# Two ends of the opening: splitting the memory out of PSUM, loading x and ctx later, and awaiting the modulated activations piece by piece

## The edit

In the lead, ScalarE writes the high part of the transposed memory from PSUM, scaled by the norm's weight per partition, and VectorE forms the low part from PSUM in one operation; the copy in SBUF between them is gone. Each group of four 128-column blocks takes four instructions of 128 columns on each of the two engines, where it took one of 512 on ScalarE and two on VectorE. The fifth raw weight piece is no longer held until the memory has landed. x and the first half of ctx are asked for after the third high group is made. In the modulation ScalarE runs one step, and the low parts two steps, behind the modulated groups; the steps that are left run on inside "lanes0". TensorE enters "lanes0" with the first low group and awaits the next one before each round of pieces.

```diff
@@ -436,9 +436,6 @@
                 sp.wait_ge(ring_used, lanes_from + RING)
             src = g.w[2 * j * P:(2 * j + 2) * P, bass.ds(g.col(i, c, g.body), CHUNK)]
-            if k == RING:
-
-                sp.wait_ge(mem_loaded, 32)
             sp.dma_start(raw_of(k), src.rearrange("(k p) n -> p k n", p=P)).then_inc(raw_landed[raw_slot(k)], 16)
         def stream_in(sp, g):
@@ -734,6 +731,7 @@
                 pool.dma_start(mem_sb[:, k, :], t["mem_2"][0, k * P:(k + 1) * P, :]).then_inc(mem_loaded, 16)
             for tile, row, n, src in row_dmas:
                 pool.dma_start(rowpack[row:row + n, tile, :], src).then_inc(rows_loaded, 16)
+            pool.wait_ge(turn_hi, 3)
             for k in range(XT):
                 pool.dma_start(x_sb[:, k, :], t["x"][0, k * P:(k + 1) * P, :]).then_inc(x_loaded, 16)
             pool.dma_start(ctx_in[:], t["ctx"][0, 0:P, :]).then_inc(ctx_loaded[0], 16)
@@ -2465,27 +2463,53 @@
                 nc.scalar.activation(cols[:, n * P:n * P + w], psum[:, 5 + n // 4, (n % 4) * P:(n % 4) * P + w],
                                      ACT.Copy).then_inc(first_act, 1)
+        MEM_W = COL["norm_mem_w_2"]
+
         def lead_act(act):
             yield
-            yield
-            for k in range(XT):
-                yield from turn_act_steps(act, k, mem_hi[:, k])
+            for n in range(4 * XT):
+                yield
+                k, g = divmod(n, 4)
+                act.wait_ge(turn_T, n + 1)
+                for b in range(4):
+                    kt = 4 * g + b
+                    ins = nc.scalar.activation(mem_hi[:, k, kt, :], psum[:, 4 + g, b * P:(b + 1) * P], ACT.Copy,
+                                               scale=cols[:, MEM_W + kt:MEM_W + kt + 1])
+                ins.then_inc(turn_hi, 1)
         def lead_dve(dve, link):
             yield
             yield
             dve.wait_ge(first_act, 3)
-            for k in range(XT):
-                yield from turn_dve_steps(dve, link, k, mem_hi[:, k], mem_lo[:, k], col_of("norm_mem_w_2"), None)
+            for n in range(4 * XT):
+                yield
+                k, g = divmod(n, 4)
+                dve.wait_ge(turn_hi, n + 1)
+                for b in range(4):
+                    kt = 4 * g + b
+                    ins = nc.vector.scalar_tensor_tensor(mem_lo[:, k, kt, :], psum[:, 4 + g, b * P:(b + 1) * P],
+                                                         cols[:, MEM_W + kt:MEM_W + kt + 1], mem_hi[:, k, kt, :].bitcast(F32),
+                                                         ALU.mult, ALU.subtract)
+                ins.then_inc(turn_lo, 1)
+            dve.sem_inc(turn_tmp, 4 * XT)
         def lead_pe(pe):
             yield
-            for k in range(XT):
-                if k == 0:
-                    pe.wait_ge(mem_loaded, 32)
-                    pe.sem_inc(turn_src, XT)
-                turn_pe(pe, k, mem_sb[:, k, :])
-                for _ in range(5):
+            pe.wait_ge(mem_loaded, 32)
+            pe.sem_inc(turn_src, XT)
+            for n in range(4 * XT):
+                k, g = divmod(n, 4)
+                if k:
+
+                    pe.wait_ge(turn_lo, g + 1)
+                for b in range(4):
+                    kt = 4 * g + b
+                    mm = nc.tensor.transpose(psum[:, 4 + g, b * P:(b + 1) * P], mem_sb[:, k, kt * P:(kt + 1) * P], ident[:])
+                mm.then_inc(turn_T, 1)
+                if n == 3:
+                    for _ in range(3):
+                        yield
+                if n >= 3:
                     yield
         XT_TILES = [(x_sb[:, 0, :], 0, [(x_loaded, 32)]), (x_sb[:, 1, :], 0, [(x_loaded, 32)]),
@@ -2576,22 +2602,19 @@
             mod_dve(dve, link, 0)
             dve.wait_ge(xt_copied, 16)
             yield
-
-            def low(n):
-                k2 = slice(2 * n, 2 * n + 2)
-                dve.wait_ge(xt_hi, n + 1)
-                nc.vector.tensor_tensor(a4_lo[:, :, k2, :], xn_T[:, :, k2, :], a4_hi[:, :, k2, :].bitcast(F32), ALU.subtract).then_inc(xt_lo, 1)
-
-            for n in range(8):
-                for kt in (2 * n, 2 * n + 1):
-                    for j in range(2):
-                        part = xn_T[:, 2 * j:2 * j + 2, kt, :]
-                        ins = nc.vector.tensor_scalar(part, part, mod_a[:, j, kt:kt + 1], mod_b[:, j, kt:kt + 1], ALU.mult, ALU.add)
-                ins.then_inc(xt_h, 1)
-                if n:
-                    low(n - 1)
-                yield
-            low(7)
+            for n in range(10):
+                if n < 8:
+                    for kt in (2 * n, 2 * n + 1):
+                        for j in range(2):
+                            part = xn_T[:, 2 * j:2 * j + 2, kt, :]
+                            ins = nc.vector.tensor_scalar(part, part, mod_a[:, j, kt:kt + 1], mod_b[:, j, kt:kt + 1], ALU.mult, ALU.add)
+                    ins.then_inc(xt_h, 1)
+                if n >= 2:
+                    k2 = slice(2 * n - 4, 2 * n - 2)
+                    dve.wait_ge(xt_hi, n - 1)
+                    nc.vector.tensor_tensor(a4_lo[:, :, k2, :], xn_T[:, :, k2, :], a4_hi[:, :, k2, :].bitcast(F32),
+                                            ALU.subtract).then_inc(xt_lo, 1)
+                yield
             lam_dve(dve, link, 0)
         def opening_pe(pe):
@@ -2599,6 +2622,11 @@
                 yield
             mod_pe(pe, 0)
             yield
+
+        def opened_pe(pe):
+            for n in range(2, 9):
+                pe.wait_ge(xt_lo, n)
+                yield
         def lam_steps_act(act):
@@ -2653,14 +2681,15 @@
             early = early_act(act)
             for lanes in plan["front"]:
                 lanes_act(act, lanes, early)
-            together(product_act, act, plan["cover"], opening_act(act), 1.0)
+            opening = opening_act(act)
+            together(product_act, act, plan["cover"], opening, 1.0, flush=False)
             for l in range(DEPTH):
                 if l:
                     together(product_act, act, plan["queries1"], norm_steps_act(act, *NORM_CTX), 1.0)
                     act.wait_ge(turn_lo, 4 * (NORM1 + 4))
                 for lanes in plan[f"lanes{l}"]:
-                    lanes_act(act, lanes)
+                    lanes_act(act, lanes, opening)
                 together(product_act, act, plan[f"beside{l}"], attention_act(act, l), ATTN_RATE[l])
                 wout_start_act(act, l)
                 if l:
@@ -2682,7 +2711,8 @@
             early = early_dve(dve, link)
             for lanes in plan["front"]:
                 lanes_dve(dve, lanes, early)
-            together(product, dve, plan["cover"], opening_dve(dve, link), 1.0)
+            opening = opening_dve(dve, link)
+            together(product, dve, plan["cover"], opening, 1.0, flush=False)
             def gated_add(gate_count):
                 return lambda eng, g, woven, rate, start: product_dve(eng, g, residual_evac(eng, g, gate_count), woven, rate, start)
@@ -2690,7 +2720,7 @@
                 if l:
                     together(product, dve, plan["queries1"], norm_steps_dve(dve, link, *NORM_CTX), 1.0)
                 for lanes in plan[f"lanes{l}"]:
-                    lanes_dve(dve, lanes)
+                    lanes_dve(dve, lanes, opening)
                 together(product, dve, plan[f"beside{l}"], attention_dve(dve, link, l), ATTN_RATE[l])
                 wout_start_dve(dve, l)
                 if l:
@@ -2711,14 +2741,15 @@
             for lanes in plan["front"]:
                 lanes_pe(pe, lanes, early)
             together(product_pe, pe, plan["cover"], opening_pe(pe), 1.0)
-            pe.wait_ge(xt_lo, 8)
+            pe.wait_ge(xt_lo, 1)
+            opened = opened_pe(pe)
             for l in range(DEPTH):
                 if l:
                     pe.wait_ge(turn_lo, 4 * (NORM1 + XT))
                     together(product_pe, pe, plan["queries1"], norm_steps_pe(pe, NORM1 + XT, NORM_CTX[2], 1), 1.0)
                     pe.wait_ge(turn_lo, 4 * (NORM1 + 4))
                 for lanes in plan[f"lanes{l}"]:
-                    lanes_pe(pe, lanes)
+                    lanes_pe(pe, lanes, opened)
                 together(product_pe, pe, plan[f"beside{l}"], attention_pe(pe, l), ATTN_RATE[l])
                 wout_start_pe(pe, l)
                 if l:
```

## The computation

```python
mod = jax.nn.silu(cond) @ w_ada + b_ada            # shift, scale, gate; for c and for c_ctx
h  = rms_norm(x, norm_w)   * (1 + scale)   + shift
hc = rms_norm(ctx, norm_w) * (1 + scale_c) + shift_c
p, pc = h @ w_in, hc @ w_in
...
mem_n = rmsnorm(mem, norm_mem_w)                   # second block
k, v = mem_n @ w_k, mem_n @ w_v
```

## Where the time went without the edit

| | before |
|---|---|
| median of 3 runs | 3784.49 us |
| the profiled execution's own time | 3786.5 us |
| its span | 3784.8 us |
| TensorE busy | 3622.6 us (96%) |
| VectorE busy | 2134.9 us (56%) |
| ScalarE busy | 1821.8 us (48%) |
| mean granted TensorE clock | 0.98 |
| first memory matmul starts | 51.62 us |
| first w_in matmul starts | 315.37 us |

### Its profile

The page is one execution under the profiler, slowest core; times in us unless marked ns, Lnnn a source line. Parts: engine busy times, 40 slices in busy tenths (PEclk is TensorE's granted clock), DMA queues, the critical chain, the costliest instruction groups (busy, mean ns, idle before and its releaser), DMA issues.

```text
span 3784.8 us, 44653 instructions
## 1 busy us (share of the span) xinstructions
PE 3622.6 (96%) x16330; PEld 2875.8 (76%) x16330; DVE 2134.9 (56%) x2487; ACT 1821.8 (48%) x2327; POOL 210.1 (6%) x391
## 2 busy tenths in 40 slices
PE   6998999999999998898999999999999999999998
PEld 3675667777887776777788888878778878888887
DVE  4666655454257645564645777455553556666644
ACT  4654654333234443453444655444344456666543
POOL 1010010000110001000001000000000000000000
PEclk8999999999999999999999999999999999999999
DMA  7887873342565664456577677666654566666665
GB/s 245 292 284 231 297 257 110 99 130 79 172 233 176 190 227 153 140 172 199 166 219 248 201 233 235 209 225 211 195 175 154 171 178 184 182 188 184 199 194 161
DMA packets 355358, 737.98 MB, mean 195 GB/s; under 512 B 25687, under 2 KB 26305, under 8 KB 351856
## 3 DMA queue, kind: packets, MB, share of 16 engines
q1 hardware_dynamic: 324800, 627.12, 53.0%
q0 software_dynamic: 30240, 107.47, 7.9%
q10 hardware_dynamic: 144, 1.05, 0.1%
HBM read 690.24 MB, written 45.31 MB: 194 GB/s over the span
## 4 chain that ended last, share of the span: by engine, by line
PE 85%; DVE 6%; ACT 3%; DMA 3%; issue 2%; POOL 1%; ACTq 0%; POOLq 0%; DVEq 0%; SPq 0%
PE psum L567 25%; PE psum L569 24%; PE psum L568 24%; PE psum L565 2%; PE psum L564 2%; DVE w_lo L470 2%; ACT w_hi L462 2%; PE psum L1071 1%; PE psum L1087 1%; PE psum L1115 1%; PE psum L1129 1%; PE psum L2190 1%; PE psum L1079 1%; DMA p<-stage 1%; DMA w_raw<-w_out 0%
## 5 line engine op out<-in xcount | busy, mean ns | idle before, releaser
L470 DVE TENSOR_TENSOR w_lo<-w_raw,w_hi 128x1024 fp32r<-128x1024 f32 x1073 | 1305.0, 1224 | 1261.4 <-ACT w_hi L462 1258.3
L462 ACT ACTIVATE w_hi<-w_raw 128x1024 fp32r<-128x1024 f32 x1073 | 1123.7, 1057 | 1193.0 <-PE psum L569 1126.0
L567 PE MATMUL psum<-w_hi,a_hi 128*128 128x512 f32 x3072 | 1229.5, 400 | 53.1 <-ACT stage L497 23.3
L569 PE MATMUL psum<-w_hi,a_lo 128*128 128x512 f32 x3072 | 1207.9, 393 | 0.0
L568 PE MATMUL psum<-w_lo,a_hi 128*128 128x512 f32 x3072 | 1207.0, 393 | 0.0
L567 PEld LDWEIGHTS psum<-w_hi,a_hi 128*128 128x128 f32 x3072 | 584.3, 190 | 190.8 <-issue 30.3
L569 PEld LDWEIGHTS psum<-w_hi,a_lo 128*128 128x128 f32 x3072 | 583.0, 190 | 125.4
L568 PEld LDWEIGHTS psum<-w_lo,a_hi 128*128 128x128 f32 x3072 | 584.0, 190 | 117.8
L567 PE MATMUL psum<-w_hi,f_hi 128*128 128x512 f32 x704 | 276.5, 393 | 2.2 <-DVE f_lo L1885 2.2
L569 PE MATMUL psum<-w_hi,f_lo 128*128 128x512 f32 x704 | 274.8, 390 | 0.0
L568 PE MATMUL psum<-w_lo,f_hi 128*128 128x512 f32 x704 | 274.6, 390 | 0.0
(11 more groups left out here) (379 smaller groups left out, 3191.6 us busy)
## 6 DMA issues: line engine op xcount, KB each, us to landing
w_raw<-w_in SPq DMA_DIRECT2D x404, 512.0 KB, 4.2
w_raw<-ffn_w_up SPq DMA_DIRECT2D x176, 512.0 KB, 3.7
w_raw<-w_ada SPq DMA_DIRECT2D x112, 512.0 KB, 5.0
w_raw<-w_out SPq DMA_DIRECT2D x96, 512.0 KB, 4.3
w_raw<-ffn_w_down SPq DMA_DIRECT2D x88, 512.0 KB, 4.7
p<-stage POOLq DMA_DIRECT2D x152, 256.0 KB, 3.9
w_raw_lanes<-w_ada SPq DMA_DIRECT2D x48, 512.0 KB, 5.2
w_raw_front<-w_ada SPq DMA_DIRECT2D x32, 512.0 KB, 5.3
```

Of the source, the lines that this page charges most:

```text
L462: nc.scalar.activation(w_hi[:, slot], raw_of(k), ACT.Copy).then_inc(hi_ready, 1)
L470: nc.vector.tensor_tensor(w_lo[:, slot], raw_of(k), w_hi[:, slot].bitcast(F32), ALU.subtract).then_inc(lo_ready, 1)
L567: nc.tensor.matmul(acc, g.hi[:, tt, kt, :], w_hi[:, slot, kk, :], start=first, stop=False)
L569: mm = nc.tensor.matmul(acc, g.lo[:, tt, kt, :], w_hi[:, slot, kk, :], start=False, stop=last)
```

## On the chip

Faster: a run takes 0.87% less time than it did.

The changed kernel takes 3753.22 us (median of four runs, 3747.75 to 3755.01); the kernel before took 3785.09 us in the same session. The ratio is 0.9913, with a 95% interval from 0.9896 to 0.9931, so 31.9 us went. The two profiled executions lie 34.3 us apart, a little more than the medians; what follows is read from them.

What follows compares the result with a forecast made beforehand. In the first 330 us TensorE was taken to wait on VectorE and ScalarE chains, early also on DMA; behind, it is nearly always busy. About 16.5 us from each end, 33 us off 3784.5, gave 3751 us, range 3739 to 3767.

Steps and rivals of the forecast that it cites:

- 16.5 us from each end: Front and far end of the first 330 us: each gains about 16.5 us, 33 us together.
- a first memory matmul near 35 us: Front: TensorE begins the memory products near 35 us, where it began them at 51.62 us.
- 2 us of the wait for weights: Front: of TensorE's 8.65 us wait for a weight piece, 2 us stay because x and ctx still share the transfers.
- 1 us of the waits that the memory's split brings: Front: of the 2.36 us transpose-slot and 8.45 us last-low-part waits, about 1 us stays with one engine turn less.
- the sum for this end: Front: 19.5 us of TensorE idle time in three waits, less the 2 us and 1 us that stay, gains about 16.5 us.
- 16.2 us of idle time: Far end: TensorE idled 16.2 us of the 26 us from 290 to 316 us.
- 2 us for the clock: Far end: TensorE's clock, 0.50 at the end and 0.80 over the next 12 us, cost some 2 us more.
- 2 us of waits left: Far end: 2 us stay because weight pieces still come at VectorE's pace during the modulation.
- two reasons: Far end: the skew removes VectorE's 0.93 us idle time behind ScalarE; TensorE awaits the first group, not the eighth.
- The strongest way to a slower kernel: Front: unheld weights delay the memory, late x stalls ScalarE and weights; 16.5 us lost; slower by over 0.2%: chance 0.02.
- The 3795 us named for this side: Whole kernel: time if the front's 16.5 us became an equal loss and small instructions lengthened the far end's chains too.

## Review

### Why the prediction was right, and where a step of it missed

The kernel went from 3785.09 to 3753.22 us because TensorE stands less in the first 330 us. Up to the second round of lanes0 it stood 27.7 us where it had stood 53.9 us, 26.3 us less, and the same matmuls took 7.9 us less, at a mean granted clock of 0.98 for 0.92. Two causes of about the same size made it, and they add up: with the front's edits alone (the memory split from PSUM, x and ctx asked for later, the fifth weight piece no longer held) the kernel took 3769.6 us, so the modulation's edits brought the rest. The forecast was 3751 us, as 16.5 us from each end.

*The front.* The forecast was a first memory matmul near 35 us, and it came at 35.90 us (51.62 before). With x, ctx and the held weights put back as they were, it came at 44.37 us; with the hold alone put back, at 37.05 us. So half of this end's gain is the loads, and nearly all of that half is that x and the first half of ctx, 3 MB that are needed much later, no longer travel beside the first weight pieces. With the fifth weight piece held until the memory has landed and x and ctx early, the fifth piece reached ScalarE at 24.88 us, and TensorE stood 7.81 us for the weights; with the same hold and x and ctx late, it came at 18.52 us, and in the changed kernel at 16.20 us. The Trainium skill says in "DMA: Bandwidth & Descriptors", section "Issuing engines are not separate DMA queues", that transfers started by the sync, scalar or gpsimd engines run on the same 16 DMA engines and interleave. By that rule, loads on GpSimd's queue delay the weights on SyncE's; the two traces that differ in x and ctx alone agree, with 24.88 and 18.52 us.

The other half is the split itself, 7.25 us with the old loads in place. Before, ScalarE stood 12.2 us for VectorE's copies of the transposed memory (in total, times, longest):

```profile
ACT mem_hi L665 <- DVE tmp L688: 12.2, 8, 2.8
```

After, VectorE and ScalarE work through the lead nearly without a pause, as these groups of the two timelines of the changed kernel show:

```profile
29.36 1.21 DVE L467 TENSOR_TENSOR w_lo<-w_raw,w_hi 128x1024 fp32r<-128x1024 f32 x1
30.50 1.12 DVE L2490 SCALAR_TENSOR_TENSOR mem_lo<-psum,cols,mem_hi 128x128 fp32r<-128x128 f32 x4
31.53 1.21 DVE L467 TENSOR_TENSOR w_lo<-w_raw,w_hi 128x1024 fp32r<-128x1024 f32 x1
32.66 3.18 DVE L2490 SCALAR_TENSOR_TENSOR mem_lo<-psum,cols,mem_hi 128x128 fp32r<-128x128 f32 x12
```

```profile
27.50 1.17 ACT L459 ACTIVATE w_hi<-w_raw 128x1024 fp32r<-128x1024 f32 x1
28.45 1.25 ACT L2476 ACTIVATE mem_hi<-psum,cols 128x128 fp32r<-128x128 f32 x4
29.45 1.20 ACT L459 ACTIVATE w_hi<-w_raw 128x1024 fp32r<-128x1024 f32 x1
30.39 2.32 ACT L2476 ACTIVATE mem_hi<-psum,cols 128x128 fp32r<-128x128 f32 x8
```

Here a step of the prediction missed. It left 2 us of the wait for weights and 1 us of the waits that the memory's split brings. Ahead of the memory products no wait for weights is left, and the waits for low parts still come to 8.3 us (1.73, 0.27, 0.58 and 5.75 us): they turned from a chain that passes between two engines into plain work of VectorE, which has about 1.03 us for each group of four small instructions and 1.13 us for each weight piece and is busy without a break from 21.81 us on. The first matmul that carries w_ada started at 11.64 us before and at 11.44 us after; from there to the memory products TensorE idled 20.7 of 40.0 us before and 9.1 of 24.5 us after. So idle time gave back 11.7 us, not 16.5, and another 3.9 us came from a term that the sum for this end did not have: the same matmuls took 15.4 us for 19.3 us, because the granted clock was 1.00 from 20 to 30 us, where it had been 0.50 from 25 to 45 us after TensorE had stood for 8.65 us. The sum held because the errors met, and that was luck. One window of each, the first before and the second after (busy time and count of TensorE, its weight loads, VectorE, ScalarE and GpSimd, then granted clock, DMA share, GB/s):

```profile
30.00:35.00 5.00, 3.91 (x13) 1.97 (x11) 3.25 (x5) 2.21 (x3) 0.00 (x0) 0.50 1.05 388
25.00:30.00 5.00, 4.15 (x24) 2.04 (x21) 5.00 (x12) 5.00 (x14) 0.70 (x2) 1.00 1.05 400
```

A part that could have eaten the gain, four instructions of 128 columns on ScalarE for one of 512, cost little. From "ScalarE: Activation LUTs", section "What ACT_TABLE_LOAD costs", of the Trainium skill an estimate is 0.29 us for each of them back to back (186 ns and 0.833 ns for each of 128 columns; the 93 ns that a scale read by pointer adds and the 93 ns by which neighbours overlap cancel). The trace has eight between 21.62 and 23.61 us, 0.25 us each, and the trace decides. Four are 1.0 us, where the one of 512 columns took 0.63 us.

*The far end.* The forecast was 16.5 us: 16.2 us of idle time and 2 us for the clock, with 2 us of waits left, which add up to 16.2 us. It gave 17.9 us, with 1.71 us left. From the start of the modulation to the second round TensorE stood 1.7 us for 16.2 us, which is 14.5 us of the gain, and shorter busy time is the other 3.4 us. But the waits left are not those named: the weights' low parts were expected to set the pace, and TensorE waited for none of them. It came so far behind VectorE that its own work from 255 us on covered all, with VectorE busy for 12.00 of the 12 us from 270 to 282 us, and the 1.71 us were for a bank behind ScalarE's order.

The prediction named two reasons, a shorter step by the skew (ScalarE one step and the low parts two steps behind the modulated groups) and a wait for the first group instead of the eighth, and did not weigh them. The runs do. With the first group awaited and the old step the kernel took 3771.0 us, no less than with the front alone (3769.6 us): TensorE entered lanes0, the first w_in product, 10 us earlier and then stood 9.48 us for a PSUM bank that ScalarE emptied only after its lambda step (an Exp that begins with a table load). With the skew and all eight groups awaited it took 3760.9 us. With both it took 3753.2 us. So the skew is the base of this end: it cuts VectorE's step from 4.59 to 3.56 us, as predicted from its 0.93 us of idle time, and it moves the lambda step behind the emptying of the banks. The place of the lambda step alone is 4.3 us of it, as a run with the old step and only that step moved shows (second round at 306.31 us for 310.61 us). The piece-by-piece wait gives 7.7 us on top of the skew. In those 7.7 us two further steps that the late entry needs are included, the last low parts and the lambda step ahead of lanes0; how much of it is theirs was not measured apart.

The clock's 2 us were sized well: the first round took 11.9 us before (315.37 to 327.23 us), at a clock of 0.80, and 11.3 us after with 1.71 us of standing in it, so 9.6 us of work, 2.3 us less.

*The other side.* The strongest way to a slower kernel was that the released weights delay the memory and that x comes too late. The first cost 0.7 us and the second nothing: the first transpose of the memory started at 15.75 us (15.02 before), and ScalarE began on x at 50.54 us with no wait for the load, though x was asked for at 24.06 us instead of 13.58 us. The 3795 us named for this side does not follow from its terms: a loss of 16.5 us alone would be 3801 us.

### What to carry to other kernels

Ask for a load by when it is needed, not as early as possible: 3 MB that could wait held the fifth weight piece back by 6.4 us (24.88 for 18.52 us). When two engines hand a value back and forth in each step, try to delay each stage by a step; here that cut the step from 4.59 to 3.56 us. A consumer's finer wait paid here only where no other in-order work (a PSUM bank behind a table load) stood in place of the coarse wait. Before splitting a wait, look up what the consumer would wait for next.

### What was not expected of the hardware

A long wait cost TensorE more than its length here. In the run with all eight groups awaited and the skew kept, it stood 7.31 us to 289.70 us, and this is the window behind it (busy time and count of TensorE, its weight loads, VectorE, ScalarE and GpSimd, then granted clock, DMA share, GB/s):

```profile
290.00:295.00 5.00, 5.00 (x16) 3.95 (x16) 1.99 (x7) 1.26 (x2) 0.00 (x0) 0.67 1.03 388
```

In the run without the skew and with the lambda step moved, it was busy for 1.66 of 7 us and had stood 5.46 us to 297.12 us:

```profile
290.00:297.00 7.00, 1.66 (x8) 1.04 (x6) 5.12 (x8) 4.42 (x6) 0.00 (x0) 0.93 1.00 373
297.00:302.00 5.00, 4.88 (x12) 3.81 (x13) 3.03 (x3) 1.60 (x3) 1.08 (x2) 0.50 0.72 231
```

TensorE is nearly full again at once, but at a clock of 0.67 and 0.50 for the next 5 us (a value between the two levels, 0.50 and 1.00, is a mean over the window). In the changed kernel the clock stayed at 1.00 after the 1.71 us that are left at the far end, but fell to 0.50 after the 5.75 us ahead of the memory products:

```profile
35.00:40.00 5.00, 4.10 (x10) 3.23 (x11) 1.98 (x5) 0.00 (x0) 0.00 (x0) 0.50 1.03 397
```

In the front the clock's part was 3.9 us of the 15.7 us gained, which an account of idle time alone does not see; the prediction counted the clock at the far end only.
